# Output projection: memory attention and x of two tiles placed ahead of the wait for the mixer

**Profile.** One profiled execution on the slowest core, in us unless ns is written; L12 is line 12 of the kernel. 1 busy time (PEld: TensorE's weight loads), 2 busy tenths in 40 slices (PEclk: granted clock), 3 DMA queues, 4 the chain that ended last, 5 costly groups with the idle time before them and its releaser, 6 DMA issues.

```text
span 1564.9 us, 21019 instructions
## 1 busy us (share of the span) xinstructions
PE 1235.7 (79%) x9340; PEld 670.5 (43%) x9340; DVE 407.6 (26%) x828; ACT 241.7 (15%) x634; POOL 18.5 (1%) x54
## 2 busy tenths in 40 slices
PE   6999979699776659775868999799876857956754
PEld 3678879686132114221315665487321313321311
DVE  4555665262110110101102353503101101101103
ACT  3223414222010000010102321212100100100100
POOL 2000000000000000000000000000000000000000
PEclk9989989899898987988868798599987976989987
DMA  9720101577999999999996620493999999999994
GB/s 307 226 81 28 41 11 59 184 270 300 409 409 409 409 409 407 410 409 409 409 403 228 178 71 1 175 376 143 409 409 409 409 409 408 409 409 409 409 409 180
DMA packets 147506, 463.64 MB, mean 296 GB/s; under 512 B 12890, under 2 KB 37244, under 8 KB 147212
## 3 DMA queue, kind: packets, MB, share of 16 engines
q1 hardware_dynamic: 145996, 457.78, 75.8%
q0 software_dynamic: 1408, 4.38, 0.8%
HBM read 455.12 MB, written 7.02 MB: 295 GB/s over the span
## 4 chain that ended last, share of the span: by engine, by line
PE 48%; DMA 42%; DVE 3%; SPq 3%; ACT 3%; issue 2%; POOL 0%; DVEq 0%; ACTq 0%; POOLq 0%
DMA slot<-in_exp_w_up 28%; DMA slot<-in_exp_w_down 8%; PE bank L1162 8%; PE bank L663 7%; DMA arena<-in_exp_w_up 5%; PE bank L1143 5%; PE bank L917 5%; PE bank L816 4%; PE bank L1173 3%; PE bank L970 3%; PE bank L964 3%; SPq L381 3%; DMA arena<-in_exp_w_down 2%; PE bank L790 1%; PE bank L1084 1%
## 5 line engine op out<-in xcount | busy, mean ns | idle before, releaser
L1162 PE MATMUL bank<-slot,hT 128*32 128x512 f32 x1536 | 232.8, 725 | 135.8 <-DMA slot<-in_exp_w_up 135.8
L1162 PEld LDWEIGHTS bank<-slot,hT 128*32 128x32 f32 x1536 | 49.5, 123 | 303.9 <-DMA slot<-in_exp_w_up 178.1
L1763 DVE SCALAR_TENSOR_TENSOR mixedT<-mixedT,bank 128x512 f32<-128x512 f32 x16 | 11.0, 687 | 510.9 <-ACT mixedT L1318 510.9
L1162 PE MATMUL bank<-slot,mixedT 128*32 128x512 f32 x768 | 98.9, 657 | 37.1 <-DMA slot<-in_exp_w_down 30.1
L1162 PE MATMUL bank<-arena,hT 128*32 128x512 f32 x512 | 80.3, 708 | 39.1 <-DMA arena<-in_exp_w_up 39.1
L1173 PE MATMUL bank<-mixedT,arena 128*128 128x512 f32 (+1 forms) x192 | 94.9, 639 | 12.7 <-ACT mixedT L1327 12.7
L1318 ACT ACTIVATE mixedT<-bank 128x512 f32<-128x512 f32 x16 | 9.6, 597 | 538.8 <-PE bank L1162 538.8
L1143 PE MATMUL bank<-arena,h 128*128 128x128 f32 (+1 forms) x384 | 81.0, 348 | 12.0 <-DVE arena L1756 7.5
L1143 PEld LDWEIGHTS bank<-arena,h 128*128 128x128 f32 (+1 forms) x384 | 61.9, 220 | 36.3 <-issue 11.6
L1775 DVE TENSOR_TENSOR x<-bank,x 128x512 f32<-128x512 f32 (+1 forms) x96 | 66.0, 687 | 41.0 <-PE bank L1173 41.0
L816 PE MATMUL bank<-mixedT,slot 128*128 128x264 f32 x256 | 64.6, 409 | 9.7 <-issue 9.7
(11 more groups left out here) (472 smaller groups left out, 1446.1 us busy)
## 6 DMA issues: line engine op xcount, KB each, us to landing
slot<-in_exp_w_up SPq DMA_DIRECT2D x96, 2048.0 KB, 24.1
slot<-in_exp_w_down SPq DMA_DIRECT2D x48, 2048.0 KB, 23.9
arena<-in_exp_w_up SPq DMA_DIRECT2D x32, 2048.0 KB, 23.7
arena<-in_exp_w_down SPq DMA_DIRECT2D x16, 2048.0 KB, 23.7
slot<-in_w_in SPq DMA_DIRECT2D x6, 1536.0 KB, 7.2
slot<-in_w_out SPq DMA_DIRECT2D x4, 2048.0 KB, 9.0
slot<-in_w_in SPq DMA_DIRECT2D x3, 2048.0 KB, 7.9
slot<-in_w_in SPq DMA_DIRECT2D x5, 1024.0 KB, 7.1
```

Of the source, the lines that this page charges most:

```text
L1162: last = pe.matmul(ps[bank + half][rows, :], lhs[:, rows], ring[buf][:, e, half * FF:(half + 1) * FF], start=first, stop=last_)
```

**Old kernel.**

- time, median of 3 runs: 1565.29 us (1562.69 to 1566.71)
- the profiled execution: 1567.09 us, span 1564.9 us
- TensorE matmul busy: 1235.7 us (79%)
- DMA on the chain that ended last: 42%
- TensorE on the chain that ended last: 48%
- HBM read: 455.12 MB, 295 GB/s over the span
- mean granted clock of TensorE: 0.887

**Reference program.**

```python
for i in range(DEPTH):                       # 2 layers
    h = rms_norm(x, P['norm_mix_g'][i])
    ...                                      # tok: 768 features of the mixer
    mixed = jnp.concatenate([tok, mem_attention(q_mem, mem_k[i], mem_v[i])], axis=-1)
    x = x + mixed @ P['w_out'][i]            # 1024 x 1024: the part that is changed
    x = x + hier_moe(rms_norm(x, P['norm_ffn_g'][i]), ...)   # router, 32 experts
```

**Patch.** The products of groups 6 and 7 (memory attention) and the addition of x now come first in each tile, the mixer's six groups last. For the first two tiles of each layer this first part is issued ahead of the wait for the mixer's norm; in layer 0 it is followed, still ahead of the wait, by 24 products with the identity into a bank that nobody reads. The wait for `t_dve` moves from the mixers into `output`; layer 0's mixer waits for `qn` in its place. In `finish` the transposes come ahead of the logits.

```diff
--- before.py
+++ after.py
@@ -797,27 +797,46 @@
                     if KT * l + n >= 2:
                         pe.wait_ge(s["o_x"], KT * l + n - 1)
                     for t, (c, m) in enumerate(TILES):
+                        last = pe.transpose(ps[2 + n % 2][0:m, 128 * t:128 * (t + 1)], oT[n % 2][:, c:c + m], ident[:, :])
+                    last.then_inc(s["oT_ps"], 1)
+                    for t, (c, m) in enumerate(TILES):
                         last = pe.matmul(ps[4 + t][0:m, 0:LG], oT[n % 2][:, c:c + m], wr[:, n, :], start=(n == 0), stop=(n == KT - 1))
                     if n == KT - 1:
                         last.then_inc(s["logit_ps"], 1)
+
+                def residual(p, n):
+
                     for t, (c, m) in enumerate(TILES):
-                        last = pe.transpose(ps[2 + n % 2][0:m, 128 * t:128 * (t + 1)], oT[n % 2][:, c:c + m], ident[:, :])
-                    last.then_inc(s["oT_ps"], 1)
-
-                pe.wait_ge(s["router_s"], l + 1)
+                        pe.matmul(p[:, c:c + m], x[0:m, t, 128 * n:128 * (n + 1)], ident[0:m, 0:m], start=False, stop=False)
+
+                def products(p, b, heads):
+
+                    for i in heads:
+                        last = pe.matmul(p[:, 0:T], buf[:, 512 * i + 128 * b:512 * i + 128 * (b + 1)], mixedT[:, i, :], start=(i == KT - 2), stop=(i == PAIRS - 1))
+                    return last
+
                 n = 0
                 for half in range(2):
                     buf = chunk_in() if l == 0 else wo1[half]
                     if l == 1:
                         pe.wait_ge(*((s["w1_in0"], 48) if half else (s["w1_in3"], 32)))
+                    if half == 0:
+                        early = [bank(), ps[(tn[0] + 1) % 2]]
+                        for b in range(2):
+                            products(early[b], b, (KT - 2, KT - 1))
+                            residual(early[b], b)
+                        for k in range(24 if l == 0 else 0):
+                            pe.matmul(ps[7][:, 128 * (k % 4):128 * (k % 4 + 1)], ident[:, :], ident[:, :], start=True, stop=True)
+                        pe.wait_ge(s["t_dve"], T_MIXED[l])
+                        pe.wait_ge(s["router_s"], l + 1)
                     for b in range(4):
-                        p = bank()
-                        for i in range(KT):
-                            pe.matmul(p[:, 0:T], buf[:, 512 * i + 128 * b:512 * i + 128 * (b + 1)], mixedT[:, i, :], start=(i == 0), stop=False)
-
-                        for t, (c, m) in enumerate(TILES):
-                            last = pe.matmul(p[:, c:c + m], x[0:m, t, 128 * n:128 * (n + 1)], ident[0:m, 0:m], start=False, stop=(t == 2))
-                        tile_done(last)
+                        if half == 0 and b < 2:
+                            tile_done(products(early[b], b, range(PAIRS)))
+                        else:
+                            p = bank()
+                            products(p, b, (KT - 2, KT - 1))
+                            residual(p, n)
+                            tile_done(products(p, b, range(PAIRS)))
                         if n > 0:
                             finish(n - 1)
                         n += 1
@@ -946,7 +965,7 @@
                 last.then_inc(s["qn_ps"], 1)
                 pe.wait_ge(s["t_act"], 8)
                 half_sums(TT[1][:, 0:PAIRS, HALF:T], 4)
-                pe.wait_ge(s["t_dve"], T_MIXED[0])
+                pe.wait_ge(s["qn"], 7)
 
             def mixer1():
                 n1 = [0]
@@ -1134,7 +1153,6 @@
                     for t, (c, m) in enumerate(TILES):
                         last = pe.transpose(ps[5 + q % 2][:, c:c + m], go[0:m, t, 128 * q:128 * (q + 1)], ident[0:m, 0:m])
                     last.then_inc(s["gm_ps"], 1)
-                pe.wait_ge(s["t_dve"], T_MIXED[1])
 
             def gather(par, bank):
```

**After the run.** The kernel needs nearly the same time, 0.43% less.

| | before | after |
|---|---|---|
| time, median of 6 runs | 1565.18 us (1562.69 to 1566.71) | 1558.41 us (1555.14 to 1560.75) |
| the profiled execution | 1567.09 us, span 1564.9 us | 1555.14 us, span 1552.9 us |
| TensorE matmul busy | 1235.7 us | 1227.7 us |
| mean granted clock | 0.887 | 0.903 |

The ratio is 0.9957, 95% interval 0.9942 to 0.9973: 6.8 us faster. The profiled execution after happens to be the fastest of its six and the one before slower than its six, so their spans differ by 12.0 us, more than the medians.

What follows compares the result with a forecast made beforehand. TensorE was taken to set the pace around the change, with DMA limiting the expert weights behind it. Layer 0's 5.3 us plus layer 1's 2.3 us made 7.6 us won, so 1557.7 us, range 1554.5 to 1561.8.

Steps and rivals of the forecast that it cites:

- Layer 0: Output projection's first two tiles: early work and fillers in the norm wait keep the full clock; tile 1 ends 5.3 us sooner.
- The overrun of the fillers: Layer 0's wait: the 24 fillers, at 0.223 us each, end near 301.2 us, about 0.9 us beyond the old start.
- What ends the wait: Layer 0, after the head sums at 292.56 us: TensorE waits for the norm and starts tile 0 at 300.36.
- Layer 1: Early work fills the 1.88 us rest: 1.9 us won, perhaps 0.5 us more if the clock rises sooner; summed as 2.3.
- Transposes ahead of the logits: After the last tile: x comes back some 0.5 us sooner, but 9.16 us of fillers end last, so 0 won.
- The gain passes through the experts one for one: Ahead of the experts: DMA waits with full buffers for TensorE, so time won there moves the whole DMA stream earlier.
- The way to slower: Clock falls in the early work: it and its fillers take 17.4 us, time about 1567 us; chance of slower 0.05.

**Why the prediction was right, and where its terms were off.**

The forecast was 1557.7 us, 7.6 us won, with a range of 1554.5 to 1561.8; the kernel went from 1565.18 to 1558.41 us, a ratio of 0.9957 (0.9942 to 0.9973). The main cause is that TensorE, which sets the pace in the output projection, no longer stands idle while VectorE ends the norm and scales the router's weights: in layer 0 the stretch from the head sums to the idle products behind the last tile shrank from 54.78 to 49.77 us, in layer 1 the stretch from the mixer's last transposes to the same point from 48.55 to 46.98 us, 6.6 us together. With the waits put back ahead of the early products and the fillers left out, so that only the new order of the products and the earlier transposes remained, the kernel took 1564.78 us against 1564.52 for the kernel before beside it, a ratio of 1.0004 (0.9986 to 1.0022): that order alone does not carry the gain.

- **Layer 0, forecast 5.3 us, measured 5.0.** Two things make it up. Work moved into the wait (the early work: four products and two additions of x): 3.50 us of it (forecast 3.3). And the granted clock: before, it fell to 0.50 in the wait, and the first tile's eight products took 6.26 us where a tile at the full clock takes 3.56. With fillers alone put into the old kernel's wait they took 3.80 us, and the stretch 52.33 us, so the clock by itself is worth 2.45 us. With the early work kept but the 24 fillers taken out, TensorE rested some 4.3 us, the clock fell, twelve products took 7.84 instead of 5.34 us, and the stretch was 51.06 us: 3.7 us won without the fillers, 5.0 with them. Moved work 3.50, clock 2.45 and the overrun below, about -1.0, add up to the 5.0 us.
- **The overrun of the fillers, forecast 0.9 us, measured about 1.** The fillers were sized too small in the sum, at 0.223 us each; they took 5.55/24 = 0.231. With 18 instead of 24 the stretch was 48.80 us, 0.97 less.
- **What ends the wait, forecast the norm: only in part.** Without the 24 fillers, the norm's last operation ended at 299.37 us, the scaling of the router's weights behind it on VectorE at 300.27, and TensorE went on at 300.56. So 0.9 us of the wait belong to weights that only the logits read. This changes no term, since the sum goes by the measured start; what it would win to move that second wait to the logits was not tested.
- **Layer 1, forecast 2.3 us, measured 1.57: the term that was mis-sized.** It was put together from 1.9 us for the filled rest and perhaps 0.5 us for a clock that rises sooner, which make 2.4 and not 2.3. The 1.9 us were right (a rest of 1.88 us is gone); the extra 0.5 us did not come. There are no fillers in layer 1, the clock is at 0.50 while the mixer's last transposes run, and it stayed there for the first 5.0 us of the early work, a little longer than the 4.4 us that the old kernel's first tile waited for it. Instead of a gain it cost 0.3 us.
- **Transposes ahead of the logits, forecast 0: the reason right, the size off by 0.2 us.** VectorE's cast beside the rank products (the routing's next products on TensorE) began 8.92 us after the first of the 41 idle products before the change and 8.38 us after it in the changed kernel, so x comes back 0.5 us sooner, as forecast. But the rank products started 0.07 us after the cast began before, and 0.81 us after the change: the idle products end last. The way from the first idle product past the rank products took 9.65 us before and 9.85 us after. The kernels with the old order here (before, and before with fillers alone) took 9.65, those with the new order and 41 idle products 9.85; why is not shown. With 37 idle products (and 18 early fillers) the rank products followed the start of the cast by 0.02 us, and this way took 9.08 us in each layer, 0.77 less than in the changed kernel; that kernel took 1550.74 us, a ratio of 0.9921 (0.989 to 0.9953).
- **The new order inside a tile, not in the forecast, costs almost nothing.** A tile's period went from 5.54 to 5.58 us.
- **The gain passes through the experts one for one: right.** The DMA share was 0.00 for 5 us ahead of layer 0's experts in both kernels. From layer 0's idle products to layer 1's last transposes the changed kernel takes 664.65 us and the one with both waits put back 664.66; the kernel before took 668.57 in its one trace, and 2.45 us of that difference are a single group of products at a lower clock. From layer 1's idle products to the end both traces take 500.44 us.
- **The way to slower did not occur.** It needed the clock to fall during the early work. The granted clock was 1.00 from the head sums through the early work and the fillers (291.06 to 300.11 us), where TensorE had no gap.

How soon the clock returns after a rest is no fixed sum. In layer 0, after a rest of more than 4 us, it came back 5.0 us after work began in the kernel before, 4.5 without the fillers, and 3.1 with both waits put back. In layer 1 TensorE runs the mixer's last transposes at 0.50 for 5.0 us, and the same early work follows at once: the clock came back 5.0 us after that work began in the changed kernel, and 2.7 us with 18 early fillers and 37 idle products. Layer 1's stretch is 1.0 us shorter in the latter (45.97 against 46.98 us). So the 2.45 us for the clock, the 1.3 us net for the fillers and the 0.3 us lost in layer 1 are each the difference of single traces, and it is partly luck that the sum came within 1 us of the measured gain. The Trainium skill, in "TensorE: Matmul & The Clock Gate", Part 1 on the clock gate, says that the number of slow matmuls at a start differs from run to run of the same kernel. The two layer-1 values, of the same code in two kernels, agree.

Left open: the kernel with 18 early fillers and 37 idle products took 1550.74 us where 1555.5 was expected. Its trace explains 9.7 us against the kernel before, the medians differ by 13.8; the interval covers both.

**What to carry to other kernels.**

Where an engine waits for one operand and the other operands are there, the order of an accumulation is free: put what is ready first, ahead of the wait. Where the clock falls in what is left of the wait, filling that rest can win more (here 1.3 us beside the 3.7 that the moved work won alone), but only up to the wait's end; a filler beyond it is delay, so size them by their measured time. Look also at which of several awaited results comes last: here it was not the norm. Making one engine's result earlier gains nothing while padding on another engine ends last: shorten the padding with it.

**What the runs showed of the hardware that was not expected.**

In layer 1 the clock came back 5.0 us after the early work began in the changed kernel, and 2.7 us after it in the kernel with 18 early fillers and 37 idle products, though layer 1's early work is the same in both. In both, TensorE had run the mixer's last transposes at 0.50 for 5.0 us right ahead of it, without the clock coming back. TensorE of the latter by stretch (the work begins at 1002.52; a mean of 0.94 over 2.00 us is 0.24 us at 0.50 and the rest at 1.00):

```profile
1002.50:1005.00 2.50, 2.50 (x8) 0.50 0.28 48
1005.00:1007.00 2.00, 2.00 (x13) 0.94 0.96 332
```

Without the fillers the clock fell in layer 0's rest of some 4.3 us (granted 0.74 on average within it, 0.50 behind it); ahead of it TensorE had been busy for 3.5 us without a gap, at 1.00.
